# A two-block network on one core: input rows in four column pieces, and the rate chain behind the first weight splits

### What does this kernel compute?

```
# setup: 256 rows of 1024; retention, FFN, dilated attention, FFN; then two layers of a second block
    proj = x @ w_in                                   # retention, the first product of all
    q, k, v, gate = jnp.split(proj, [RET_QK, 2 * RET_QK, 2 * RET_QK + RET_V], axis=-1)
    ...
    mu = jnp.mean(y, axis=-1, keepdims=True)
    ...
    log_a = -RG_C * r.astype(jnp.float32) * jax.nn.softplus(-lam.astype(jnp.float32))   # second block
```

### Which lines change?

The input comes in four pieces of 256 columns (256 KB each): pieces 0 and 1 on ScalarE's queue behind the identity matrix, pieces 2 and 3 on GpSimd's queue. Each has a semaphore. The rest of the constants follows on ScalarE's queue. SyncE loads tile 1 when piece 0 has landed, tile 2 when piece 1 has. TensorE transposes piece 0 and piece 1, then value tile 0, piece 2, value tile 1, piece 3, value tiles 2 to 4, the vectors, and goes on with value tile 5. The transposed pieces lie in banks 4 to 7. ScalarE and VectorE alternate weight parts 0 to 3 with the copies of the pieces, then do parts 4 and 5, and only then turn to the vectors, the Exp and the rate chain. The loops leave out steps that would make parts 2 to 5, since these are made already.

```diff
+        def x_piece(eng, g):
+            eng.dma_start(xr[:, :, T * g:T * (g + 1)], x_in.rearrange("(c p) d -> p c d", p=P)[:, :, T * g:T * (g + 1)]) \
+                .then_inc(x_in_s[g], 16)
...
-                    elif b == 2:
-                        sp.wait_ge(x_in_s, 16)
+                    elif b in (1, 2):
+                        sp.wait_ge(x_in_s[b - 1], 16)
...
-            pool.dma_start(xr[:, :, :], x_in.rearrange("(c p) d -> p c d", p=P)).then_inc(x_in_s, 16)
+            x_piece(pool, 2)
+            x_piece(pool, 3)
...
-            act.dma_start(cst[:, :], consts).then_inc(const_in, 16)
-            hi(0)
-            hi(1)
+            act.dma_start(cst[:, 0:P], consts[:, 0:P]).then_inc(ident_in, 16)
+            x_piece(act, 0)
+            x_piece(act, 1)
+            act.dma_start(cst[:, P:], consts[:, P:]).then_inc(const_in, 16)
             for g in range(4):
+                hi(g)
                 act.wait_ge(x_turned, g + 1)
-                A(xh[:, 2 * g:2 * g + 2, :], acc[:, 2 * g:2 * g + 2, :], ACT.Copy).then_inc(x_hi, 1)
+                A(xh[:, 2 * g:2 * g + 2, :], ps[:, 4 + g, :].rearrange("p (b t) -> p b t", b=2), ACT.Copy) \
+                    .then_inc(x_hi, 1)
+            hi(4)
+            hi(5)
             act.wait_ge(rows_in_vec, 1)
...
             for m in range(16):
-                hi(m + 2)
+                if m >= 4:
+                    hi(m + 2)
...
-            lo(0)
-            lo(1)
+            for g in range(4):
+                lo(g)
+                dve.wait_ge(x_hi, g + 1)
+                b = slice(2 * g, 2 * g + 2)
+                V.tensor_tensor(xl[:, b, :], ps[:, 4 + g, :].rearrange("p (b t) -> p b t", b=2),
+                                xh[:, b, :].bitcast(F32), ALU.subtract).then_inc(x_lo, 1)
+            lo(4)
+            lo(5)
...
             for m in range(16):
-                lo(m + 2)
+                if m >= 4:
+                    lo(m + 2)
...
+            def turn_x(g):
+                pe.wait_ge(x_in_s[g], 16)
+                for j in range(2):
+                    for c in range(NC_T):
+                        b = 2 * g + j
+                        ins = nc.tensor.transpose(ps[:, 4 + g, j * T + c * P:j * T + (c + 1) * P],
+                                                  xr[:, c, b * P:(b + 1) * P], ident)
+                ins.then_inc(x_turned, 1)
...
+                    if b == 0:
+                        turn_x(0)
+                    if b < 3:
+                        turn_x(b + 1)
...
+                    if b == 4:
+                        pe.wait_ge(const_in, 16)
+                        pe.wait_ge(vec_in, 16)
+                        nc.tensor.transpose(ps_x[0:104, 0, 0:P], vec[:, 0:104], ident).then_inc(rows_in_vec, 1)
...
-            for b in range(DB):
-                for c in range(NC_T):
-                    ins = nc.tensor.transpose(acc[:, b, c * P:(c + 1) * P], xr[:, c, b * P:(b + 1) * P], ident)
```

More of the change, by code:

```diff
@@ L226, in build @@
         m_hi, m_lo = sem("m_hi"), sem("m_lo")
-        const_in, vec_in, x_in_s, retc_in, attc_in = sem("const_in"), sem("vectors_in"), sem("x_in"), sem("retc_in"), sem("attc_in")
+        const_in, vec_in, ident_in, retc_in, attc_in = sem("const_in"), sem("vectors_in"), sem("identity_in"), sem("retc_in"), sem("attc_in")
+        x_in_s = [sem(f"x_in{g}") for g in range(4)]
         x_turned, x_hi, x_lo = sem("x_turned"), sem("x_hi"), sem("x_lo")
@@ L1057, in norm @@
                             updated(n - 1)
-            lo(0)
-            lo(1)
+            for g in range(4):
[6 more added lines that the diff above has]
+            lo(5)
+            dve.wait_ge(ident_in, 16)
             dve.wait_ge(const_in, 16)
@@ L1067, in _ @@
             V.tensor_tensor(spw[:, 1, :], spw[:, 0, :], lam, ALU.max).then_inc(sp_abs, 1)
[L1068 to L1071, removed]
             dve.wait_ge(sp_exp, 1)
@@ L1809, in values @@
                     b, n = g0 + m, n0 + m // 4
+                    if b == 0:
+                        turn_x(0)
+                    if b < 3:
+                        turn_x(b + 1)
                     wait_tile(b, None, 0)
                     if b < 4:
-                        pe.wait_ge(x_lo, max(b + 1, 2))
+                        pe.wait_ge(x_lo, b + 1)
                     if m % 4 == 0 and m >= 8:
@@ L1838, in norm @@
                         turn(k, c, b)
-            pe.wait_ge(const_in, 16)
-            pe.wait_ge(x_in_s, 16)
-            for b in range(DB):
-                for c in range(NC_T):
-                    ins = nc.tensor.transpose(acc[:, b, c * P:(c + 1) * P], xr[:, c, b * P:(b + 1) * P], ident)
[L1845 to L1848, removed]
+            pe.wait_ge(ident_in, 16)
             values(0, 0, 16)
```

### What did one profiled run look like?

How to read it: one execution, slowest core, us unless ns; L and a number is a source line. 1 busy time by engine, 2 the same in 40 slices (tenths; PEclk the granted TensorE clock), 3 DMA queues, 4 the chain that set the end, 5 groups by cost and what they waited for, 6 DMA issues and landing times.

```text
span 2814.0 us, 49487 instructions
## 1 busy us (share of the span) xinstructions
PE 2758.4 (98%) x17443; PEld 2470.6 (88%) x17443; DVE 2012.6 (72%) x3324; ACT 1572.3 (56%) x2753; POOL 32.2 (1%) x63
## 2 busy tenths in 40 slices
PE   8999999999999999999999999998999999999999
PEld 7888888888887889999998888887999999988887
DVE  6767675676766869977886555577799678855555
ACT  4355454555545665557775555566555677645554
POOL 0000000000000000000000000000000000000000
PEclk9999999999999999999999999999999999999999
DMA  6445656654554445554445555553455444455555
GB/s 213 156 152 180 196 179 197 184 174 135 184 193 157 143 146 173 182 179 139 140 143 173 193 194 194 192 165 111 161 184 180 164 137 142 144 200 192 191 192 170
DMA packets 164945, 480.21 MB, mean 171 GB/s; under 512 B 15840, under 2 KB 58848, under 8 KB 164672
## 3 DMA queue, kind: packets, MB, share of 16 engines
q1 hardware_dynamic: 161424, 467.72, 50.7%
q0 software_dynamic: 3232, 10.20, 1.1%
q10 hardware_dynamic: 144, 0.34, 0.0%
HBM read 477.02 MB, written 1.18 MB: 170 GB/s over the span
## 4 chain that ended last, share of the span: by engine, by line
PE 89%; DVE 6%; ACT 2%; DMA 1%; issue 1%; DVEq 0%; ACTq 0%; SPq 0%; POOLq 0%
PE ps L1685 22%; PE ps L1686 22%; PE ps L1687 22%; PE ps L1723 10%; PE ps L1724 5%; PE ps L2240 4%; DVE wl L932 2%; DMA raw<-stream_dram 1%; DVE arena L1373 1%; ACT wh L433 1%; DVE xr L952 1%; PE ps L2206 1%; PE ps L1698 1%; PE ps L1979 0%; PE ps L2022 0%
## 5 line engine op out<-in xcount | busy, mean ns | idle before, releaser
L932 DVE TENSOR_TENSOR wl<-raw,wh 128x1024 fp32r<-128x1024 f32 x878 | 1073.9, 1224 | 552.5 <-ACT wh L433 545.2
L433 ACT ACTIVATE wh<-raw 128x1024 fp32r<-128x1024 f32 x878 | 927.9, 1058 | 459.5 <-DMA raw<-stream_dram 445.3
L1685 PE MATMUL ps<-xs,wh 128*128 128x256 f32 x2576 | 743.5, 289 | 2.2 <-DVE wl L932 2.0
L1686 PE MATMUL ps<-xs,wh 128*128 128x256 f32 x2576 | 729.0, 283 | 0.0
L1687 PE MATMUL ps<-xs,wl 128*128 128x256 f32 x2576 | 728.5, 283 | 0.0
L1685 PE MATMUL ps<-wh,mh 128*128 128x512 f32 x1304 | 510.0, 391 | 1.9 <-DVE wl L932 1.6
L1687 PE MATMUL ps<-wh,ml 128*128 128x512 f32 x1304 | 507.8, 389 | 0.0
L1686 PE MATMUL ps<-wl,mh 128*128 128x512 f32 x1304 | 507.6, 389 | 0.0
L1685 PEld LDWEIGHTS ps<-xs,wh 128*128 128x128 f32 x2576 | 494.1, 192 | 3.9 <-DVE wl L932 3.1
L1686 PEld LDWEIGHTS ps<-xs,wh 128*128 128x128 f32 x2576 | 494.6, 192 | 0.1
L1687 PEld LDWEIGHTS ps<-xs,wl 128*128 128x128 f32 x2576 | 493.8, 192 | 0.0
(11 more groups left out here) (300 smaller groups left out, 2550.4 us busy)
## 6 DMA issues: line engine op xcount, KB each, us to landing
raw<-stream_dram SPq DMA_DIRECT2D x878, 512.0 KB, 3.3
arena<-norm_rows POOLq DMA_DIRECT2D x32, 128.0 KB, 3.6
picks<-bias_scratch SPq DMA_DIRECT2D x24, 128.0 KB, 3.7
arena<-bias_scratch SPq DMA_DIRECT2D x24, 128.0 KB, 3.9
arena<-keys_dram POOLq DMA_DIRECT2D x16, 128.0 KB, 3.6
arena<-ret_c_dram POOLq DMA_DIRECT2D x1, 1344.0 KB, 6.1
xr<-x_dram POOLq DMA_DIRECT2D x1, 1024.0 KB, 8.0
arena<-rg_w_dram POOLq DMA_DIRECT2D x4, 128.0 KB, 3.5
```

The lines of the kernel that those rows point to most:

```text
L433: A(wh[b % 4][:, :, :], raw[:, b % 4, :].rearrange("p (a b) -> p a b", a=DB), ACT.Copy) \
L932: V.tensor_tensor(wl[b % 4][:, :, :], raw[:, b % 4, :].rearrange("p (a b) -> p a b", a=DB), wh[b % 4][:, :, :].bitcast(F32), ALU.subtract) ...
L1685: M(out_ap, lh, rh, start=first, stop=False, skip_group_check=skip)
L1686: M(out_ap, lh, rl, start=False, stop=False, skip_group_check=skip)
```

### How long did it take before?

| what | value |
|---|---|
| median of 3 runs | 2815.55 us (2815.54 to 2817.21) |
| profiled execution, its own time | 2815.82 us |
| its span, first to last instruction | 2814.0 us |
| mean granted TensorE clock | 0.996 |
| TensorE busy | 2758.4 us, 98% |
| VectorE busy | 2012.6 us, 72% |
| ScalarE busy | 1572.3 us, 56% |
| moved by DMA | 480.21 MB |

### What did the forecast say?

TensorE, with 89% of the chain, was taken as the bound. Tile 6 starting 1.8 us later plus 2.1 us of half clock gave +3.9 us on the median 2815.55, so 2819.5 us; range 2815.8 to 2822.2.

### Faster or slower?

The kernel needs nearly the same time, 0.15% more.

The changed kernel took 2820.11 us (median of 20 runs, 2815.31 to 2824.58); the kernel before took 2815.72 us beside it (20 runs, 2812.89 to 2818.13). The ratio is 1.0015 with a 95% interval of 1.0010 to 1.0021: slower by about 4.4 us (the interval is 2.8 to 5.9 us), where 3.9 were forecast. It is under the 0.2% that the prediction counts as no change, yet 20 runs of each kernel tell it clearly from nothing.

The account below looks back on a forecast made before the run.

Parts of the forecast that it names:

- The front: Start of the kernel: tile 0 at 8.3 us instead of 12.93, tile 4 at 22.0 instead of 26.5.
- the half-clock part: Tile 0, begun with TensorE less warmed up: 4.2 us instead of 3.61, a loss of 0.6.
- the 1.1 of the sum: Eight input transposes now between value tiles: 1.0 to 1.7 us lost, taken as 1.1.
- Pieces in time: Input load: piece 1 lands early enough, a landing by 7.3 us costing nothing; late pieces, 2821.5 us, had 13%.
- what I called free: Input load: piece 1 needed by about 7.2 us; a landing by 7.3 costs nothing.
- my 6.5: Input load: the landing time in us taken for piece 1, off the path.
- The step on weight tile 1: Before tile 1: its low part follows by 11 us, TensorE needs it at 13, so no cost.
- The new wait: Ahead of tile 6: serial path of 9.05 us from tile 4's end, TensorE standing 6.2; tile 6 1.8 us later.
- The one sign that was off: Ahead of the rate chain: VectorE idle for some 2 us, with ScalarE's Exp near 25.3 us.
- The clock: Behind the stand ahead of tile 6: half clock, costing 2.1 us; its absence, 2817.4 us, had 11%.
- the rival without a stall: Tile 6: chain off TensorE's way, start at 27.5 us, 4.45 earlier, 2811.1 us in all; chance 7%.
- The sum: Whole kernel: +1.8 for tile 6 and +2.1 for the clock, +3.9 us, giving 2819.5 us.

Follow-up runs that it names:

- e1: Changed kernel with the rate chain cut into threes behind low parts 8 to 17, copy and Exp behind high part 7; ratio to before 0.9993.
- e2: Changed kernel with TensorE transposing the vectors behind tile 2 instead of tile 4, so the Exp is early; ratio to before 0.9997.
- e9: e6 with TensorE multiplying zeros (five products of 256 columns) ahead of the first transposes; 2811.18 against 2817.64 us, ratio to before 0.9978.
- e4: Kernel before, input in one request, with only the rate chain moved behind low part 5 and the Exp early; ratio to before 1.0011.
- e3: Changed kernel with 26 unread matmuls of 512 columns between tiles 5 and 6, where TensorE stands; ratio to before 0.9998.
- e6: e1 with the retention constants in four requests, behind tiles 4, 6, 8 and 10; ratio to before 0.9995.
- e5: Kernel before, input in one request, with only the rate chain cut into twos behind low parts 2 to 15; ratio to before 0.9991.
- e10: e9 with 9 unread products of 512 columns ahead of tile 1, to hold the clock; ratio to before 0.9986.
- e11: e9 run once more, unchanged, on the same chip; ratio to before 0.9984.
- e7: e6 with weight tile 1 asked for at once and not behind piece 0; ratio to before 1.0001.
- e8: e7 with TensorE multiplying zeros (5 products of 256 columns) ahead of the input; ratio to before 0.9993.

### Why was the prediction right?

**The front: right in place and nearly in size.** Tile 0 at 8.44 us against 8.3, with the half-clock part as an estimate of 4.2 us (8.44 to 13.1, where its last matmul hands over, is 4.66, near the upper bound), tile 4 at 22.44 against 22.0. The term sized too low is tile 0, by 0.5 us; transposes and the slower first matmuls behind them took 1.2, as the 1.1 of the sum.

**Pieces in time: right, with less slack than I gave it, and with some luck.** Pieces 0 and 1 were transposed at 5.84 and 7.23 us, piece 1 just at what I called free. The same requests brought piece 1 at 8.21 us in e1 and 8.04 in e2, with tile 0 at 8.98 and 8.81, and the profiled execution of the changed kernel was one of the fast ones; so 8.44 is one draw, and 8.3 the good end of it. The rule of the Trainium skill ("DMA: Bandwidth & Descriptors", "Queues, rings and completion order") that a DMA engine serves its queues in turn, an estimate of 7 us by the trace's rate, was nearer than my 6.5; 8.0 and 8.2 lie behind both. The step on weight tile 1 ("its low part follows by 11") was wrong by 2 us: high part 1 waited until 10.61 and low part 1 ended at 12.9. It cost only some 0.2 us (tile 1 began 0.57 us behind the transposes at 13.10, tile 2 0.35 behind those at 16.53), because tile 0, mostly at half clock, lasted until 13.1. e9 shows the same 13.6 us as a bound as soon as tile 0 is fast.

**The new wait: right.** From the end of tile 4 (25.16) to tile 6 it took 8.98 us against 9.05 forecast, each link as priced; the stand was 5.96 against 6.2 us. e1, which takes the chain off that path, and e2, which takes off its first link, show the cause; e4 shows that the move is a loss without the pieces too, there with the late weight tiles 4 and 5 in place of the late Exp. The one sign that was off is VectorE's idle time ahead of the chain, 2.90 us for some 2.

**The clock: right, sized slightly low.** 2.1 us forecast, 2.4 us by e3 (5.29 less 2.89). Without this term the forecast would have been 2817.4.

**What the prediction missed** did not bear on its number: the rival without a stall was priced at 4.45 us of gain at tile 6, and at tile 7 e1 has 1.6. The retention constants, pushed from 13.4 to 17.4 us by the later transpose of the last piece, hold up weight tile 6; the move of that request past two value tiles belonged in the list of what the change moves. With these constants out of the way (e6) the gain is 3.5 us. It is not all the pieces': e5, which leaves the input alone and only takes the chain off the path, has 1.9 of it. Against e5 the pieces lose 0.3 us at tile 7 in e1 and win 1.6 in e6, of a head start of 4.5; the rest went into the slower tile 0 (5.26 us in e6, 3.50 in e5) and the eight transposes between tiles. At LN e6 is 0.9 us ahead of e5, and the medians show none of it.

**The sum:** +3.9 forecast, +4.8 at tile 7, +5.4 at LN, +4.4 in the medians. The terms are right one by one, two of them a little low (tile 0 by 0.5 us, the clock by 0.3). That the total meets the median within 0.5 us is partly luck, since the median is uncertain by 1.5 us and differences of that size arise behind the first tiles.

### What carries over to other kernels?

Work taken from ahead of one wait must be followed to the next buffer that runs dry: a block of 5 us that doesn't fit into the slack of any one tile has to be cut, not moved, and two edits on two engines (the late transpose, the late chain) can join into one serial path that is longer than either makes alone. A stand of a few microseconds should be priced with the slower clock behind it, and can be halved in price by work that nobody reads. When one wait is gone, look at the transfers whose request the change has shifted: weight tile 6, a half-megabyte load asked for 2 us behind one of 1.3 MB, took about 8 us to land in e1. And try the small edit first: in the traces the chain cut into twos (e5) gains more than the pieces do on top of it.

### What did the runs show of the hardware?

**The same idle time gives either clock.** Near 704 us (701 to 710), ahead of a layer norm, TensorE stands 2.03 us in every version. In the kernel before, the changed one, e3, e4, e10 and e11 the 28 small matmuls behind it (the first transposes of the norm) took 3.4 us, in e1, e2 and e5 to e9 they took 5.02. The timelines and windows of the kernel before and of e5:

```profile
704.68 3.39 PE L1698 MATMUL ps<-arena 128*128 128x128 f32 x28 [2.03 <-DVE arena L995]
```

```profile
705.00:708.00 3.00, 3.00 (x28) 2.88 (x26) 2.91 (x6) 2.76 (x7) 0.00 (x0) 1.00 0.59 240
```

```profile
702.90 5.02 PE L1703 MATMUL ps<-arena 128*128 128x128 f32 x28 [2.03 <-DVE arena L995]
```

```profile
705.00:708.00 3.00, 3.00 (x18) 2.96 (x18) 1.90 (x4) 1.70 (x6) 0.00 (x0) 0.62 0.12 49
```

So this place adds nothing or 1.6 us. What decides it isn't shown; the start alone doesn't, for the norm came at 704.68 us in the kernel before (full clock) and at 704.74 in e7 (5.02 us). The stand of 2.12 us in e9 was followed by half clock too, those of 3.03 (e2) and 2.80 us were not, and one of 2.96 us in the changed kernel was (its row stands below: 4.87 us for 28), while one of 2.96 us at 1017 us in e10 was not (2.05 us for 16). All of 3.33 us and more were, and none of 1.43 us ahead of the norms near 225 and 420 us. Behind a stand the first matmuls can still be fast, six of them in e9. This switch between the two levels is one plausible part of why runs of one kernel lie 4 to 11 us apart and why medians follow the first tiles only within some 3 us; that was not tried.

**Idle times late in the program differ too.** The stand at 1973 us was 4.77 us before and 2.96 us in the changed kernel, with no edit there; it is where the changed kernel's profiled execution got 1.8 us back. It lay between 2.8 and 3.2 us in e3, e5, e6 and e8 to e11 too, and between 4.3 and 4.8 us in e1, e2, e4 and e7. So a difference of two spans of single executions holds 2 us of this. Its cause was not tried.

```profile
1975.32 4.87 PE L1714 MATMUL ps<-arena,xr 128*128 128x128 f32 x28 [2.96 <-DVE arena L1007]
```
